# The scatter of a mixture-of-experts layer as 64-row products in two halves of TensorE's array

### What is the reference?

```python
def _hier_moe(x, w_rg, b_rg, w_re, b_re, w_gate, w_up, w_down):
    ...
    w = p_grp * v / jnp.sum(v, axis=-1, keepdims=True)
    e = g_star[:, None] * EXPERTS_PER_GROUP + idx
    ...
    def expert_block(args):
        xb, eb = args
        h = jax.nn.silu(xb @ w_gate[eb]) * (xb @ w_up[eb])
        return h @ w_down[eb]
    ...
    y = jnp.zeros((T, D), x.dtype).at[tok_s].add(ys[dest] * w_s[:, None].astype(x.dtype))
```

### What was edited?

The selection matrix is one 128-row tile without zero-filled rows. VectorE makes it with one addition over 128 partitions in place of two over 64. Each product of the scatter takes 64 rows of `sel` and of `yw`: rows 0 to 63 for column half 0, rows 64 to 127 for column half 1. The two halves write different banks. GpSimd no longer zeroes the halves of `sel`, and their semaphore goes. The number of products and their columns stay.

```diff
-        sel = [w_(6912 + 256 * h, 256) for h in range(2)]
+        sel = w_(6912, 256)
...
-                for h in range(2):
-                    pool.wait_ge(*((S["pads_zeroed"], 3 + L) if h == 0 else (S["sel_zeroed"], 2 * L + 1)))
-                    pool.memset(sel[h][64 - 64 * h:128 - 64 * h, :], 0.0).then_inc(S["sel_zeroed"], 1)
...
                     for t in range(NT):
                         for h in range(2):
-                            last = mm(bank[2 * t + h][:, :], sel[h][:, 128 * t:128 * t + 128], yw, start=False, stop=end,
+                            p = slice(64 * h, 64 * h + 64)
+                            last = mm(bank[2 * t + h][:, :], sel[p, 128 * t:128 * t + 128], yw[p, :], start=False, stop=end,
                                       skip_group_check=extra)
...
-                dve.wait_ge(S["sel_zeroed"], 2 * (L + 1))
...
                     dve.wait_ge(s_eq, eq_done)
-                    for h in range(2):
-                        p = slice(64 * h, 64 * h + 64)
-                        v.tensor_tensor(sel[h][p, :], eq[0][p, :], eq[1][p, :], ALU.add).then_inc(s[h], 1)
+                    v.tensor_tensor(sel, eq[0], eq[1], ALU.add).then_inc(s, 1)
```

More of the change, by code:

```diff
@@ L168, in program @@
             "router_ps gneg_ready gexp_done eneg_ready eexp_done assign_ready pos_ps slot_ready pick_ready "
-            "gather_ps gather_act gather_dve rows_ps rows_evac sel_zeroed offs_ready xw_ready gu_done gu_evac turn_done "
-            "silu_done h_ready down_done y_evac sel_ready sel_half eq_done sc_out dve_step act_step "
+            "gather_ps gather_act gather_dve rows_ps rows_evac offs_ready xw_ready gu_done gu_evac turn_done "
+            "silu_done h_ready down_done y_evac sel_ready eq_done sc_out dve_step act_step "
             "z1_done z1_evac z1_rope gl_done gT_ready gl_evac kdup_done ct_ps ct_evac blk_zeroed blk_ready cmp1_done cmp1_gelu hc_ps hc_evac cmp2_done "
@@ L853, in moe @@
                             pe.wait_ge(v["y_evac"], c)
-                            pe.wait_ge(v["sel"], 2 * c)
+                            pe.wait_ge(v["sel"], c)
                             scatter(v["out"], extra=True)
@@ L1546, in expert @@
                         dve.wait_ge(S["sc_out"], e + (NE - 1) * L)
-                        select(0, e, S["eq_done"], e * 2 + (2 * NE * L + 2), (S["sel_half"], S["sel_ready"]))
-                select(0, 0, S["eq_done"], 2 * NE * L + 2, (S["sel_half"], S["sel_ready"]))
+                        select(0, e, S["eq_done"], e * 2 + (2 * NE * L + 2), S["sel_ready"])
+                select(0, 0, S["eq_done"], 2 * NE * L + 2, S["sel_ready"])
                 with dve.Fori(1, NE - 1) as e:
@@ L1560, in moe @@
                             c = e * (NWIN - 1) + w
-                            select(w, e, vo["eq"], c * 2, (vo["sel"], vo["sel"]))
+                            select(w, e, vo["eq"], c * 2, vo["sel"])
                             dve.wait_ge(vo["silu"], c)
@@ L1565, in moe @@
                 dve.wait_ge(S["sc_out"], (NE - 1) * (L + 1))
-                select(0, NE - 1, S["eq_done"], 2 * NE * (L + 1), (S["sel_half"], S["sel_ready"]))
+                select(0, NE - 1, S["eq_done"], 2 * NE * (L + 1), S["sel_ready"])
             mixer0()
```

### What does the profiler show before the change?

The page is one execution under the profiler, slowest core; times in us unless marked ns, Lnnn a source line. Parts: engine busy times, 40 slices in busy tenths (PEclk is TensorE's granted clock), DMA queues, the critical chain, the costliest instruction groups (busy, mean ns, idle before and its releaser), DMA issues.

```text
span 1375.0 us, 14285 instructions
## 1 busy us (share of the span) xinstructions
PE 1298.2 (94%) x5380; PEld 574.6 (42%) x5380; DVE 311.0 (23%) x822; ACT 210.2 (15%) x486; POOL 79.5 (6%) x122
## 2 busy tenths in 40 slices
PE   8999999999999999997999899999999999999996
PEld 7867433333333333332446447433333333333332
DVE  3434111111111111113234835111111111111113
ACT  1301100110110010101124731100100110010101
POOL 0000000000000000000101420000000000000000
PEclk9999999999999999999899999999999999999999
DMA  9954589999999999999943035689999999999991
GB/s 359 391 204 154 210 322 393 394 394 394 394 395 395 394 394 394 394 394 386 246 168 123 1 131 181 219 322 393 394 394 394 394 395 395 394 394 394 394 395 73
DMA packets 188753, 444.95 MB, mean 324 GB/s; under 512 B 4000, under 2 KB 8320, under 8 KB 188720
## 3 DMA queue, kind: packets, MB, share of 16 engines
q1 hardware_dynamic: 186992, 439.43, 86.5%
q0 software_dynamic: 1584, 5.04, 1.1%
q10 hardware_dynamic: 144, 0.02, 0.0%
HBM read 443.43 MB, written 1.05 MB: 323 GB/s over the span
## 4 chain that ended last, share of the span: by engine, by line
PE 63%; SPq 20%; DMA 9%; DVE 4%; ACT 3%; issue 2%; POOL 0%; DVEq 0%; ACTq 0%
PE bank L732 21%; SPq L234 20%; PE bank L751 10%; PE bank L743 9%; DMA ring<-in_l_expert_w_up 8%; PE bank L503 5%; PE bank L441 4%; PE bank L472 4%; PE bank L721 2%; ACT work L1066 1%; PE bank L463 1%; PE bank L426 1%; PE bank L625 1%; PE bank L594 1%; PE bank L714 1%
## 5 line engine op out<-in xcount | busy, mean ns | idle before, releaser
L732 PE MATMUL bank<-ring,work 128*64 128x512 f32 x1024 | 452.4, 595 | 24.4 <-DMA ring<-in_l_expert_w_up 24.4
L733 PE MATMUL bank<-ring,work 128*64 128x512 f32 x1024 | 452.9, 595 | 0.0
L732 PEld LDWEIGHTS bank<-ring,work 128*64 128x64 f32 x1024 | 135.3, 137 | 320.6 <-issue 313.4
L751 PE MATMUL bank<-work 128*128 128x512 f32 x512 | 236.6, 605 | 10.7 <-DVE work L1540 3.3
L743 PE MATMUL bank<-ring,work 128*64 128x512 f32 x512 | 232.2, 596 | 6.7 <-issue 6.7
L744 PE MATMUL bank<-ring,work 128*64 128x512 f32 x512 | 232.3, 597 | 0.0
L1511 DVE TENSOR_TENSOR work<-work,bank 128x256 f32<-128x256 f32 x64 | 27.0, 422 | 598.2 <-ACT work L1058 598.1
L751 PEld LDWEIGHTS bank<-work 128*128 128x128 f32 x512 | 92.0, 189 | 119.6 <-issue 97.2
L1062 ACT ACTIVATE work<-bank 128x512 f32<-128x512 f32 x62 | 37.0, 597 | 665.6 <-PE bank L733 665.6
L733 PEld LDWEIGHTS bank<-ring,work 128*64 128x64 f32 x1024 | 135.3, 137 | 0.0
L743 PEld LDWEIGHTS bank<-ring,work 128*64 128x64 f32 x512 | 69.9, 138 | 150.2 <-issue 148.7
(11 more groups left out here) (238 smaller groups left out, 754.5 us busy)
## 6 DMA issues: line engine op xcount, KB each, us to landing
ring<-in_l_expert_w_gate SPq DMA_DIRECT2D x64, 2048.0 KB, 19.2
ring<-in_l_expert_w_up SPq DMA_DIRECT2D x64, 2048.0 KB, 22.2
ring<-in_l_expert_w_down SPq DMA_DIRECT2D x64, 2048.0 KB, 19.1
ring<-in_l_w_in SPq DMA_DIRECT2D x9, 2048.0 KB, 19.6
ring<-in_l_w_out SPq DMA_DIRECT2D x2, 2048.0 KB, 20.5
ring<-in_l_w_out SPq DMA_DIRECT2D x8, 512.0 KB, 17.9
ring<-in_l_w_in SPq DMA_DIRECT2D x2, 1024.0 KB, 8.6
work<-in_l_ln_g POOLq DMA_DIRECT2D x4, 512.0 KB, 7.5
```

What stands on the lines that cost most here:

```text
L732: mm(bank[4][0:64, :], window[:, k, :], wg[:, k, :], start=(k == 0), stop=(k == KT - 1))
L733: last = mm(bank[4][64:128, :], window[:, k, :], wu[:, k, :], start=(k == 0), stop=(k == KT - 1))
L751: last = mm(bank[2 * t + h][:, :], sel[h][:, 128 * t:128 * t + 128], yw, start=False, stop=end, skip_group_check=extra)
```

### How fast was the old version?

| what | value |
| --- | --- |
| time, median of 3 runs | 1376.53 us (1375.35 to 1377.0) |
| span of the profiled execution | 1375.0 us |
| TensorE (PE) busy | 1298.2 us, 94% |
| VectorE (DVE) busy | 311.0 us, 23% |
| DMA over the span | 444.95 MB, mean 324 GB/s |
| DMA from 300 to 600 us, and from 960 to 1320 us | 394 to 395 GB/s |
| DMA in slices 5 and 6 of 40 (137 to 206 us), and 25 and 26 (825 to 894 us) | 210 and 322, 181 and 219 GB/s |
| start of a scatter to the start of the next, from 201 to 319 us | 14.85 us |
| start of gate and up (L732) after a wait for its weights: 1293.51 and, two experts later, 1325.43 us | 15.96 us for each |
| wait of L732 for the up matrix, in all | 24.4 us |
| issue of a gate and an up load; next issue, a down load | 180.85 and 181.32; 200.56 us |
| last scatter's end to the end of the span, layer 1 | about 11 us of layernorm and store |

### Did it help?

The edit hardly moved the run time (-0.48%).

The kernel after takes 1370.44 us (median of 6 runs, 1368.93 to 1372.09) against 1376.50 us (6 runs of before, 1375.35 to 1380.97): ratio 0.9952, 95% interval 0.9937 to 0.9966. That is half a per cent and clear of the noise: 6.1 us, where 15.5 us were forecast. The profiled execution has a span of 1368.6 us, 6.4 us shorter.

What follows compares the result with a forecast made beforehand. Expert stages were taken as bound first by TensorE, then by DMA at 394 GB/s. Stage starts (7.8 us) and ends (9.0 us) gave 16.8 us, or 1359.7 us; taking back 1.3 us made 1361 us, range 1356 to 1368.

Steps and rivals of the forecast that it cites:

- Row halves side by side: In each scatter, row halves writing different banks run in parallel as four pairs of passes: 3.70 becomes about 1.85 us.
- Most of the cut becomes a wait: In rounds where the DMA engines set the pace, a shorter scatter only lengthens TensorE's wait for an up matrix.
- Starts of the stages: Scatters of experts 0 and 1 and one addition shorten, so the next weight load comes 3.9 us earlier; two layers 7.8 us.
- Ends of the stages: After the last wait for weights, shorter scatters win 4.5 us per layer, 9.0 us in two layers.
- 1.3 us of doubt: Taken back from the 16.8 us sum for a possible lower clock and a branch that may not start earlier.
- three scatters lie on the chain: At each stage's end, after the last wait for weights, three scatters give 1.85, 1.7 and 1.0 us.
- the low clock: Idle gaps of nearly 3 us per round may leave the array at the lower clock as an ending starts; within 1.3 us.
- the branch ahead of the last expert: At a stage's end, this branch may not start earlier; covered within the 1.3 us taken back.
- The scatter of expert 30, ahead of the branch: Second of the three scatters at a stage's end, counted as winning 1.7 us per layer.
- The last scatter: Third scatter at a stage's end, counted as 1.0 us because the layernorm needs only its first four passes.
- The strongest other way: Row halves don't overlap and shape changes lose a 0.43 us pass; ten scatters grow 4 us, 1381 us; slower had chance 0.04.

### Why was the prediction wrong?

**Row halves side by side: right.** A scatter of eight passes was to fall from 3.70 to 1.85 us; it measured 1.94 to 1.99 us. The array ran two 64-row products that write different banks at the same time. The Trainium skill, TensorE: Matmul & The Clock Gate, section Measured speedup vs the span model, gives 3.07x for four row tiles; here two row tiles gave 3.67 / 1.96 = 1.87x.

**Most of the cut becomes a wait: right.** In the loop the weights at 394 GB/s set 15.96 us per expert, and TensorE's wait for the up matrix grew from 24.4 to 96.5 us in all.

**Starts of the stages: right, 3.9 us forecast per layer, 3.83 and 3.82 us measured.** Two scatters and one addition stand ahead of the down product that frees a ring slot, the load queue is idle there, and the whole stream of weights moves earlier. The forecast's terms, 2 x 1.8 and 0.4 us, add up to 4.0 and not to 3.9 us; a scatter gave 1.7 us here.

**Ends of the stages: this step failed.** 9.0 us less 1.3 us of doubt was forecast; the traces show 3.24 us lost. The step read "three scatters lie on the chain", gave their cuts in full and put only 1.3 us against the low clock and the branch ahead of the last expert, both of which it named. Three terms were wrong:

- *The scatter of expert 30, ahead of the branch.* It lost its 1.5 us per layer to the idle time behind it, which grew from 1.91 to 3.45 us and from 4.78 to 6.37 us. TensorE's sequencer waits for the gated product of expert 31, reads the largest count and passes a branch that isn't taken; from that product to the last down product this takes the same time in the two kernels, 4.46 and 4.50 us in layer 1, 7.34 and 7.42 us in layer 0. The branch alone is 3.55 and 3.61 us of it in layer 1, 6.28 us in layer 0. The scatter runs beside it and only hides it. With the wait alone moved inside the branch, the last down product started 1.5 us sooner in both layers; with the whole branch out, it followed the scatter at once.
- *The low clock.* It was forecast as part of 1.3 us and cost 7.1 us: 1.57 and 1.63 us in the gate and up passes of expert 30, behind a wait for weights of 2.8 us, and 1.21 and 2.68 us in the last down product, which ran at a granted clock of 0.57 in layer 1 (1.2 GHz in most of its passes) behind a gap of 3.45 us, and at 1.00 (2.4 GHz) before, behind 1.91 us. With products of no use put into these gaps the last down product ran at the full clock and the kernel took 1365.12 us instead of 1370.44; for expert 30 they won nothing, so there the clock is read from the traces and not shown by a run.
- *The last scatter.* 1.0 us was taken for its first four passes; 0.26 us came. The passes of the two column halves now end together, and VectorE then needs 1.29 us for both statistics, where it did the first during the passes of the second half.

**The main cause** of 6.1 us in place of 15.5 us is therefore that the stage ends gave nothing: the branch held the moment of the last down product, and the gaps that the faster scatter opened let the clock fall. Taking the branch out of both kernels shows it: 1368.39 us before and 1356.99 us after, so the same change is worth 11.4 us there. By the terms above, of the 12.2 us between 9.0 us won and 3.24 us lost, 7.1 us are the clock, 3.1 us the branch's hidden time, 1.5 us the last scatter, and the rest the scatters' 1.7 and 1.5 us where 1.85 and 1.7 us were taken. But 3.9 us of the clock's share lie in the last down product, behind the gap that the branch leaves, and went with it when the branch was taken out (3.6 us for that product in both layers, where it had taken 6.4 and 6.6 us). So the branch is behind 7.0 us, and the low clock at expert 30 behind 3.2 us.

**The strongest other way**, that the halves don't overlap and the time rises to 1381 us, didn't come: the scatter would have stayed at 3.7 us.

What stays open is why TensorE's untaken branch takes so long. The Trainium skill, Advanced Engine Details and Errata, section Control Flow Timing, gives about 108 ns for a compare-and-branch. The traces don't agree for this one: 3.4 to 6.3 us on TensorE, while the untaken branches of ScalarE, GpSimd and VectorE on the same count took 0.05 to 0.06 us. The last section has a lead, a load of instructions that lies inside each of the long ones.

### What carries over to other kernels?

Before a shorter product is counted on the chain, ask what its sequencer is doing meanwhile: if a wait, a register read or a branch runs beside it, the product only hides them, and the sum has to start from the signal that they wait for. A branch that is never taken can cost more than the product ahead of it: on TensorE here 3.4 to 6.3 us, for a scatter of 1.9 us. Where the DMA engines bound a loop, a faster TensorE means longer gaps, and the code behind the loop inherits the clock that they leave; look at the granted clock of the ending, and price its passes at both levels. A gap of known length can be filled with cheap products, but only where it is surely longer than the filling.

### What did the runs show of the hardware that was not expected?

**A rhythm of the clock.** In the loop that the DMA engines bound, the clock falls and rises in a rhythm. These are the first gate passes of six experts in a row in the kernel after, with the gap ahead of each (start, length of the pass, idle before):

```profile
468.91 0.61 PE L729 MATMUL bank<-ring,work 128*64 128x512 f32 x1 [1.08 <-DMA ring<-in_l_expert_w_up]
...
484.87 0.61 PE L729 MATMUL bank<-ring,work 128*64 128x512 f32 x1 [2.77 <-DMA ring<-in_l_expert_w_up]
...
500.83 1.08 PE L729 MATMUL bank<-ring,work 128*64 128x512 f32 x1 [2.77 <-DMA ring<-in_l_expert_w_up]
...
516.80 0.61 PE L729 MATMUL bank<-ring,work 128*64 128x512 f32 x1 [1.09 <-DMA ring<-in_l_expert_w_up]
...
532.76 0.61 PE L729 MATMUL bank<-ring,work 128*64 128x512 f32 x1 [2.77 <-DMA ring<-in_l_expert_w_up]
...
548.72 1.08 PE L729 MATMUL bank<-ring,work 128*64 128x512 f32 x1 [2.77 <-DMA ring<-in_l_expert_w_up]
```

Of two equal gaps of 2.77 us the first leaves the clock up and the second finds it down; the slow round then eats 1.7 us of the next gap (1.08 us), and the pattern starts again, mostly every third expert (now and then every fourth). Before the change the gaps were 1.05 us and no round was slow. Within the loop this costs nothing, because the weights still set the round. Which expert the rhythm makes slow at the end differs between executions and between layers, and is worth 1.6 us each time: expert 30 was slow in both layers of the kernel after and in layer 0 alone of the same kernel without the branch.

**A long branch and a load of instructions.** This is what the DMA engines moved from 1344.94 to 1348.55 us in the kernel after, while TensorE's sequencer stood at the untaken branch of layer 1 (the rate in 40 slices, and the one packet, of the queue that carries instructions):

```profile
GB/s 0 0 0 0 0 0 0 0 0 0 182 0 0 0 0 0 0 0 0 0 0 0 0 0 0 0 0 0 0 0 0 0 0 0 0 0 0 0 0 0
...
q8 instruction: 1, 0.02, 2.0%
```

The four traces with this branch (before, after, with added products, with the wait moved) have it in both layers, eight times in all, and each time exactly one 16 KB packet of this queue (q8) lies inside the branch and ends 1.43 to 1.50 us before the branch does. In layer 1 the packet starts 0.92 to 0.96 us after the branch, which then takes 3.39 to 3.61 us; in layer 0 it starts 3.70 to 3.75 us after it in three traces, and the branch takes 6.24 to 6.28 us, but 1.24 us after it in the fourth, and it takes 3.77 us. The weights moved at 381 to 384 GB/s meanwhile in all four of layer 0. (In one of the eight, an 8 KB packet of the other instruction queue, q14, lies inside the branch too.) Without the branch no such packet comes behind expert 30's scatter in layer 1. So the length of the branch goes with the moment at which a block of instructions is fetched, and not with the DMA load alone. That TensorE waits for that block is argued from these times; no run shows it, and why the packet starts late in layer 0 stays open.

**The same code at two speeds.** The routing stretch ahead of the experts, the same code in all kernels but for two small zero fills on GpSimd, took 9.59 to 12.43 us in different executions and layers, with a granted clock of 1.00 at the short end and 0.73 at 12.42 and 12.43 us. So two single profiles can differ by 3 us and more where nothing was changed.
